# Another order for the next tile's front in a chunked RWKV-7 mixer: LoRA transposes, gate product and first cumulative product

### What does this kernel compute?

```python
log_w = -softplus(-(decay_base + tanh(w_lo) @ w_decay_up)) - 0.5
decay = exp(-exp(log_w))
a = sigmoid(aaa_base + a_lo @ w_aaa_up)
g = sigmoid(g_lo) @ w_gate_up
def step(S, inp):                      # one token, per head
    r_t, w_t, k_t, v_t, kk_t, a_t = inp
    sa = einsum('bhvk,bhk->bhv', S, -kk_t)
    S = S * w_t + sa * (kk_t * a_t) + v_t * k_t
    return S, einsum('bhvk,bhk->bhv', S, r_t)
```

### Which lines change?

TensorE's stream and one line of ScalarE's are written in another order; no operation is added or dropped. `f_loraT` goes between the two halves of level 4. The gate product leaves `f_z`, as `f_gate`, and goes behind level 5. The first product of `f_cum`, as `f_cum1`, goes between the two halves of level 6, and waits for both finishes of VectorE instead of one. The wait for the next tile's inputs goes ahead of level 6. On ScalarE the copy to `loraT` goes behind level 4's copies. In the start-up front of tile 0 the products stay in their order.

```diff
--- before.py
+++ after.py
@@ -650,12 +650,16 @@
                 pe.wait_ge(loraT_a.sem, loraT_a.at(t))
                 mm(B[1][:], loraT[0:64, 0:P], wlo[0:64, :], start=True, stop=True).then_inc(z_p.sem, 1)
                 mm(B[0][:], loraT[64:128, 0:P], wlo[64:128, :], start=True, stop=True).then_inc(z_p.sem, 1)
+
+            def f_gate(t):
                 pe.wait_ge(z_d.sem, z_d.at(t, 1))
                 mm(B[1][:], loraT[:, P:2 * P], wga[:], start=True, stop=True).then_inc(z_p.sem, 1)
 
+            def f_cum1(t, u):
+                pe.wait_ge(lwa_d.sem, lwa_d.at(t))
+                mm(B[0][:], fc[u][:, FC_TI:FC_TI + P], lw[:], start=True, stop=True).then_inc(cum_p.sem, 1)
+
             def f_cum(t, u):
-                pe.wait_ge(lwa_d.sem, lwa_d.at(t, 1))
-                mm(B[0][:], fc[u][:, FC_TI:FC_TI + P], lw[:], start=True, stop=True).then_inc(cum_p.sem, 1)
                 pe.wait_ge(gate_a.sem, gate_a.at(t))
                 mm(B[1][:], fc[u][:, FC_TE:FC_TE + P], lw[:], start=True, stop=True).then_inc(cum_p.sem, 1)
                 pe.wait_ge(exp_a.sem, exp_a.at(t, 2))
@@ -718,7 +722,7 @@
                 m.then_inc(sc_p.sem, 1)
                 turn_l(1)
 
-            def level(t, j, last=LEVELS - 1):
+            def level(t, j, last=LEVELS - 1, between=None):
 
                 n = 2 * (j - 1)
                 for g in range(2):
@@ -730,6 +734,8 @@
                     for h in range(4):
                         m = mm(B[2 + g][:, h * P:(h + 1) * P], ET[g][:, h], M[g][:, h], start=True, stop=True)
                     m.then_inc(x_p.sem, 1)
+                if between is not None:
+                    between()
                 for g in range(2):
                     pe.wait_ge(x_a.sem, x_a.at(t, n + g + 1))
                     if j == 1:
@@ -746,7 +752,7 @@
                         m = mm(B[6 + g][:, h * P:(h + 1) * P], X[g][:, h], MT[g][:, h], start=True, stop=True)
                     m.then_inc(mt_p.sem, 1)
 
-            def level6(t):
+            def level6(t, between):
 
                 n = 2 * MASKED
                 lo, hi = slice(0, 64), slice(64, P)
@@ -887,6 +894,8 @@
                 pe.wait_ge(ret_in[0].sem, 32)
                 f_loraT(0, 0)
                 f_z(0, 0)
+                f_gate(0)
+                f_cum1(0, 0)
                 f_cum(0, 0)
 
             def body(t, u, i):
@@ -895,12 +904,12 @@
                 level(t, 1)
                 level(t, 2)
                 level(t, 3)
-                f_loraT(t + 1, 1 - u)
-                level(t, 4)
+                level(t, 4, between=lambda: f_loraT(t + 1, 1 - u))
                 f_z(t + 1, 1 - u)
                 level(t, 5)
-                level6(t)
+                f_gate(t + 1)
                 pe.wait_ge(ret_in[1 - u].sem, (i + 1 + u) * 32)
+                level6(t, lambda: f_cum1(t + 1, 1 - u))
                 f_cum(t + 1, 1 - u)
                 chunk(t, u, i, False, LEVELS - 1)
 
@@ -1040,8 +1049,8 @@
                 level(t, 3)
                 f_lora(t + 1, 1 - u)
                 f_kksq(t + 1)
+                level(t, 4)
                 f_loraT(t + 1)
-                level(t, 4)
                 f_z(t + 1, 1 - u)
                 level(t, 5)
                 f_gate(t + 1, 1 - u)
```

### Where does the old version spend its time?

How to read it: one execution, slowest core, us unless ns; L and a number is a source line. 1 busy time by engine, 2 the same in 40 slices (tenths; PEclk the granted TensorE clock), 3 DMA queues, 4 the chain that set the end, 5 groups by cost and what they waited for, 6 DMA issues and landing times. The chain is left out here.

```text
span 1758.8 us, 22939 instructions
## 1 busy us (share of the span) xinstructions
PE 1512.1 (86%) x8498; PEld 973.7 (55%) x8498; DVE 836.1 (48%) x1382; ACT 374.2 (21%) x653; POOL 341.9 (19%) x286
## 2 busy tenths in 40 slices
PE   6999999588998899788999479923999999995887
PEld 3555566377887778677887235521444444442443
DVE  5333211457767767678685654440111111123776
ACT  3010110122222222222230122200222222221332
POOL 0000000043341542515422101112000000002231
PEclk9999999799989989999897689956999999997999
DMA  9655442401022020120100342259999999944331
GB/s 391 261 190 201 157 162 98 193 1 64 2 76 76 3 77 14 66 76 1 47 13 1 115 171 109 100 209 352 419 396 378 369 375 376 388 169 152 128 115 61
DMA packets 65394, 288.03 MB, mean 164 GB/s; under 512 B 7184, under 2 KB 24208, under 8 KB 54424
## 3 DMA queue, kind: packets, MB, share of 16 engines
q1 hardware_dynamic: 53176, 243.00, 36.2%
q0 software_dynamic: 12128, 43.78, 6.7%
HBM read 204.18 MB, written 82.61 MB: 163 GB/s over the span
## 5 line engine op out<-in xcount | busy, mean ns | idle before, releaser
L1989 PE MATMUL ex_ps<-ex_w,ex_xT 128*128 128x512 f32 x512 | 226.9, 596 | 0.8 <-ACT ex_xT L2035 0.8
L292 PE MATMUL pj_ps<-pj_wh,pj_xh 128*128 128x448 f16 (+1 forms) x576 | 196.3, 341 | 14.4 <-DVE pj_wl L181 14.4
L292 PE MATMUL pj_ps<-pj_wl,pj_xh 128*128 128x448 f16 (+1 forms) x576 | 196.2, 341 | 0.0
L292 PE MATMUL pj_ps<-pj_wh,pj_xl 128*128 128x448 f16 (+1 forms) x576 | 196.1, 340 | 0.0
L1400 POOL TENSOR_TENSOR mx_ET<-mx_G,mx_mc 128x512 f32<-128x512 f32 x80 | 116.7, 1475 | 206.2 <-DVE mx_G L1157 178.8
L1989 PEld LDWEIGHTS ex_ps<-ex_w,ex_xT 128*128 128x128 f32 x512 | 95.4, 191 | 109.4 <-issue 109.3
L2069 DVE SCALAR_TENSOR_TENSOR ex_th<-ex_th,ex_ps 128x256 f32<-128x256 f32 x32 | 13.5, 421 | 233.1 <-ACT ex_th L2039 233.1
L2002 PE MATMUL ex_ps<-ex_w,ex_hidT 128*128 128x512 f32 x256 | 115.2, 593 | 0.5 <-issue 0.5
L731 PE MATMUL mx_ps<-mx_M,mx_ET 128*128 128x128 f32 x672 | 92.8, 294 | 10.3 <-DVE mx_M L1153 8.6
L2267 PE MATMUL fi_gate<-h_rows,fi_hh 128*128 128x512 f16 x288 | 87.9, 388 | 14.0 <-DVE fi_hl L181 14.0
L731 PEld LDWEIGHTS mx_ps<-mx_M,mx_ET 128*128 128x128 f32 x672 | 87.4, 207 | 19.0 <-issue 18.9
(11 more groups left out here) (363 smaller groups left out, 2633.0 us busy)
## 6 DMA issues: line engine op xcount, KB each, us to landing
ex_w<-in_w SPq DMA_DIRECT2D x32, 2048.0 KB, 14.9
ex_w<-in_w SPq DMA_DIRECT2D x32, 1024.0 KB, 9.9
sorted_h<-pj_zero POOLq DMA_DIRECT2D x32, 512.0 KB, 3.1
ex_x<-sorted_h SPq DMA_DIRECT2D x32, 512.0 KB, 9.8
sorted_y<-ex_y SPq DMA_DIRECT2D x32, 512.0 KB, 10.0
proj<-pj_out SPq DMA_DIRECT2D x72, 224.0 KB
pj_w<-in_w_mixed SPq DMA_DIRECT2D x4, 1792.0 KB, 14.0
mx_sh<-proj SPq DMA_DIRECT2D x8, 896.0 KB, 5.0
```

What stands on the lines that cost most here:

```text
L292: mm = nc.tensor.matmul(bank[b][:, 0:width], x[:, m, k], packed(y, u, mixed)[:, k], start=(k == 0 and n == 0), stop=(k == KD - 1 and n == 2))
L1989: m = mm(B[u][:], xT[u][:, k], w13[w][:, k], start=(k == 0), stop=(k == KD - 1))
```

### What were the times without the change?

| | |
|---|---|
| median of 3 runs | 1758.16 us (1755.16 to 1760.24) |
| the profiled execution | 1760.41 us |
| its span, first to last instruction | 1758.8 us |
| TensorE busy in the span | 1512.1 us (86%) |
| VectorE busy | 836.1 us (48%) |
| ScalarE busy | 374.2 us (21%) |
| GpSimd busy | 341.9 us (19%) |
| mean granted TensorE clock | 0.928 of 2.4 GHz |

### Faster or slower?

The edit saved 0.76% of the run time.

The changed kernel took 1745.59 us (median of 4 runs, 1744.46 to 1746.45), the kernel before, run beside it, 1759.2. The ratio is 0.9924, 95% interval 0.9908 to 0.9941. That is faster, 13.6 us by the medians where 9.5 were forecast, and inside the range (1740 to 1757). The profiled execution took 1745.61 us.

A forecast was written before the change was run, and what follows sets the result against it. The prediction took TensorE's work and the short waits between its products as the bound; 0.93 + 0.26 = 1.19 us a tile, 9.5 over eight, taken from 1758.2 gave 1748.7 us, range 1740 to 1757.

The forecast's parts named there:

- Level 4, 0.45 us that die: Level 4's second half starts 0.45 us earlier, behind ScalarE's Square; lost at level 5, where VectorE's decay add stays put.
- Level 5, 0.93 us: Level 5's second half starts 0.93 us earlier, its copy held behind both tanh on ScalarE; new TensorE wait some 1.4 us.
- Level 6 and the cumulative products, 8.70 us: From level 5's second half to the column sums: 8.70 us in the new order instead of 8.96, a gain of 0.26.
- The sum, 1.19 us a tile: Level 5's 0.93 plus level 6's 0.26 us, 1.19 a tile, 9.5 us over eight tiles.
- the cover that the prediction named: Gate product and level 6's first half, 2.02 us, cover VectorE's later finish at 1.20, leaving 0.82 spare.
- VectorE: Behind the chunk VectorE's wait for TensorE shrinks from 1.1 to about 0.4 us a tile; TensorE stays the bound.
- The shorter tile only shifts when it comes: Stretches at 1.2 GHz among turns and grams are only shifted in time by the change; counted as zero.
- the rival that had no low stretch left: No stretch at 1.2 GHz in any tile: some 10 us more gain, 1738 us; chance 0.06.
- The rule that the prediction set aside on that row: Recent activity lifts TensorE's clock from its lower default, which speaks against new gaps; set aside for gaps of this size.
- VectorE and GpSimd: Level 5's masks on GpSimd hold one more VectorE operation, adds 1.11 us later, gain 0.08 a tile, 1757.5; chance 0.06.
- All four waits go: All four TensorE waits of the next tile's front vanish without returning elsewhere: 22 us, 1736; chance 0.04.
- Slower: First cumulative product, ahead of level 6's second half, waits for late VectorE finishes: 12 us slower, 1770; chance 0.04.

The follow-up runs named there:

- e1_lora: Of the change only the LoRA transposes inside level 4, with the copy to loraT behind level 4's copies, against the kernel before: 1761.26 us, ratio 1.0006.
- with the clock held: 18 unread products a tile added in TensorE's waits: kernel before 1748.21 us, changed kernel 1739.41, changed kernel with level 5's copies ahead of both tanh 1729.58.
- e2_gate: Of the change only the gate product behind level 5, against the kernel before: 1755.37 us, ratio 0.998.
- e3_cum: Of the change only the first cumulative product between the halves of level 6, against the kernel before: 1745.44 us, ratio 0.9917.
- e4_gate_cum: The changed kernel with the LoRA transposes and the copy to loraT put back as before: 1744.82 us, ratio 0.9911 to the kernel before.
- f1_copies_first: The changed kernel with level 5's two ScalarE copies ahead of both tanh instead of behind: 1742.40 us, ratio 0.9913 to the kernel before.
- f2_copies_first_no_lora: The changed kernel with level 5's copies ahead of both tanh, and LoRA transposes and copy to loraT back ahead of level 4: 1745.19 us, ratio 0.9919.

### Why was the prediction right, and where its size was off?

- **Level 4, 0.45 us that die.** Right. The second half comes 0.52 earlier (522.76 + 3.77 = 526.53 for 527.05), the decay add stands where it stood, and `e1_lora` gives nothing.
- **Level 5, 0.93 us.** Right: the second half at 534.52 (530.75 + 3.77) for 534.60 forecast. The new wait is 1.10 for some 1.4, and level 4's 0.38 for some 0.5.
- **Level 6 and the cumulative products, 8.70 us.** Measured from 530.75 to 539.54, 8.79. In its pieces (forecast ahead): second half 3.71, 3.67; gate 0.97, 0.96; level 6's first half 1.05, 1.07; first cumulative product 0.96, 1.05; second half 1.05, 1.08; second cumulative product 0.96, 0.96. No wait stands among them.
- **The sum, 1.19 us a tile.** Measured 1.28. Up to the column sums it is 1.18 (539.54 + 3.77 = 543.31 for 544.49); the difference is the last step, from the column sums to the chunk's first product, 0.81 now (539.54 to 540.35) and 0.91 before (544.49 to the row below). Eight times 1.28 is 10.2; with the clock held 8.8 came in the medians, and 7.8 in tiles 1 to 7 of the profiled executions (487.54 and 479.71), where seven times 1.28 is 9.0 and the changed kernel still had one stretch at 1.2 GHz.

```profile
545.40 0.68 PE L778 MATMUL mx_ps<-mx_R,mx_qT 128*128 128x256 f32 x2
```

- **The parts.** The prediction put 0.93 on level 5 and 0.26 on level 6, as they follow each other along the path. By moves the same sum reads otherwise: the gate product gains 0.93 at level 5 and costs 0.97 behind it, about nothing (`e2_gate`), the cumulative product alone brings 1.0 (`e3_cum`), the two together 1.23 (`e4_gate_cum`), all three 1.28. What the gate product adds beside the cumulative product is the cover that the prediction named, for VectorE's finish. The text named what each place gains, but not that one of the three moves carries most of the change.
- **VectorE.** Right: 0.40 us of slack behind the chunk, 0.4 forecast, and TensorE stays the bound.
- **The clock: the mis-sized term.** "The shorter tile only shifts when it comes" was wrong, and the sum carried zero for it. Tiles 1 to 7 went from 0.95 to 0.97 and 0.98, worth some 4 to 7 us; it lies between the forecast and the rival that had no low stretch left, and has the same sign in both measurements. That the time came out 4 us below the forecast is no merit of the working: the order gave what it said, the clock the rest. One reason for the zero was the wait of 1.7 us at the loop's end with the next tile at 1.00. The changed kernel has the counterexample, in its tile 3: the tile begins behind a wait of 2.01 us at the loop's end, and 0.82 us later the clock is at 0.50, which is 1.2 GHz, for 3.41 us (rows below). The rule that the prediction set aside on that row, that recent activity lifts the clock from its lower default (the Trainium skill, page "TensorE: Matmul & The Clock Gate", section "What's actually happening"), goes with these rows. They don't show that this wait alone brings the stretch on: no run changes it by itself.

```profile
557.58 0.65 PE L678 MATMUL mx_ps<-mx_ident,mx_e 128*128 128x128 f32 x4 [2.01 <-issue]
```

```profile
558.40:561.81 3.41, 3.31 (x16) 2.58 (x15) 0.00 (x0) 2.21 (x4) 0.00 (x0) 0.50 0.77 235
```

- **The other rivals.** VectorE and GpSimd: the decay add kept its distance from the Square (3.77 us earlier, both), so no further operation was held. All four waits go: 10.4 us came back at the copies. Slower: the first cumulative product (536.45) has no wait ahead of it.

### What carries over to other kernels?

Ahead of a product look at the in-order queue of the engine that hands it its operand: work that is put into a wait pays only if that queue lets the copy come earlier, and here one of the three moves (the cumulative product between two halves that waited for a copy) brought 1.0 of the 1.28 us a tile. The gate product gave some 0.2 beside it and nothing alone, and the transposes gave something only once ScalarE's queue was reordered. Add up the moves by themselves as well as the places, since a product that leaves one wait is paid for where it lands. And where a stage's granted clock is below 1, compare tiles at full clock first, then the times; if the two don't agree, idle products in TensorE's short waits tell whether the clock has taken or given the difference.

### What was not expected of the hardware?

In this kernel the clock reacts to waits of 0.77 to 2.0 us, those that the 18 products filled, and its answer to a small shift is not small. Tile 2 of before, as stretches at either clock (same columns as the windows above), then a later stretch of tile 3 of after:

```profile
489.80:496.30 6.50, 5.35 (x32) 3.82 (x33) 3.67 (x6) 2.87 (x6) 0.00 (x0) 1.00 0.65 222
496.30:509.95 13.65, 11.56 (x51) 9.48 (x50) 9.18 (x13) 1.03 (x2) 9.39 (x8) 0.50 0.24 100
509.95:563.60 53.65, 48.51 (x406) 44.06 (x405) 40.79 (x75) 14.25 (x29) 18.33 (x12) 1.00 0.03 12
```

```profile
572.05:575.46 3.41, 2.93 (x13) 2.67 (x14) 2.90 (x5) 0.59 (x1) 3.33 (x3) 0.50 0.00 0
```

In before the clock falls among the grams, 6.5 us into the window of the earlier trace rows, and stays at 1.2 GHz for 13.65 us; in this tile of after it falls behind the wait of 2.00 us ahead of level 1 (L705's, in the table of waits) and is back after 3.41. So the same products with the same waits among the grams had low stretches of either length, and a tile that is 1.26 us shorter (`f1_copies_first`) can lose all of it to them. Nor is it the same in every execution of a kernel: one of six of `f2_copies_first_no_lora` took 1732.48 us at a mean granted clock of 0.934, the others 1744.52 to 1746.95 at 0.924 or 0.925. That 18 short products in the waits removed nearly all of these stretches from tiles 1 to 7 shows that TensorE's waits there bring them on. The Trainium skill, page "TensorE: Matmul & The Clock Gate", section "A second HAM failure mode: psum-queue depth-cycling", tells of another kernel in which frequent short idles between groups of products make the clock swing between its two levels. The runs agree, with 10.0 us of 1758.2 won back in the kernel before by the filling alone. What decides at which place of a tile a stretch begins was not settled, nor which of the three filled places is the one that counts, nor whether as many products at another place would do as much; they were not tried apart.
